# Near steps of 13 slots with four score pairs inside the convolution, one attention step less, and the final norm's weight awaited later

**Profile.** One profiled execution on the slowest core, in us unless ns is written; L12 is line 12 of the kernel. 1 busy time (PEld: TensorE's weight loads), 2 busy tenths in 40 slices (PEclk: granted clock), 3 DMA queues, 4 the chain that ended last, 5 costly groups with the idle time before them and its releaser, 6 DMA issues.

```text
span 1726.7 us, 53256 instructions; the slowest of 8 cores (1715.1 to 1726.7 us)
## 1 busy us (share of the span) xinstructions
PE 1482.2 (86%) x15728; PEld 1004.9 (58%) x15728; DVE 1225.1 (71%) x2959; ACT 1172.7 (68%) x2638; POOL 665.8 (39%) x839
## 2 busy tenths in 40 slices
PE   0598888898888898898888857699999999999995
PEld 0477777677777777777677733344444444444442
DVE  2467675457777777777777765588878888788873
ACT  4476666548788787888787764466666666666663
POOL 2011010012222222222222221477776777777774
PEclk9799999999999999999999977799999999999997
DMA  8789995337898999988977699567767776677753
GB/s 230 202 220 263 278 283 129 93 84 146 185 191 198 207 195 187 196 191 191 182 171 156 154 239 238 152 171 187 176 162 185 179 181 167 178 179 184 175 157 94
DMA packets 488916, 316.62 MB, mean 183 GB/s; under 512 B 417696, under 2 KB 424192, under 8 KB 487936
## 3 DMA queue, kind: packets, MB, share of 16 engines
q1 hardware_dynamic: 488640, 313.22, 76.7%
HBM read 139.60 MB, written 72.88 MB: 123 GB/s over the span
## 4 chain that ended last, share of the span: by engine, by line
PE 49%; issue 12%; ACT 10%; DVE 9%; DMA 9%; SPq 8%; POOL 1%; DVEq 1%; ACTq 0%; POOLq 0%
PE PJ L514 19%; PE PJ L1483 8%; PE PJ L1501 5%; PE QP L659 3%; PE QP L1542 3%; SPq L410 3%; ACT P L835 2%; PE QP L581 2%; DMA pT<-P 2%; DVE Lt L1691 2%; SPq L480 2%; DMA xf<-x 2%; PE QP L1529 1%; PE PX L681 1%; DMA stg<-w_in 1%
## 5 line engine op out<-in xcount | busy, mean ns | idle before, releaser
L514 PE MATMUL PJ<-hT,w_sb 128*128 128x256 bf16 x4128 | 495.8, 275 | 22.6 <-ACT xpad L802 9.7
L514 PEld LDWEIGHTS PJ<-hT,w_sb 128*128 128x128 bf16 x4128 | 399.8, 98 | 89.4 <-issue 31.5
L835 ACT ACTIVATE P<-LG,nm 128x384 bf16<-128x384 f32 (+1 forms) x512 | 306.9, 601 | 124.8 <-DVE nm L1084 110.4
L1084 DVE CUSTOM_DVE_ANT_0 LG<-QP,biasQ_sb,nsk 128x384 f32<-128x384 f32 (+1 forms) x512 | 290.8, 608 | 119.4 <-PE QP L659 114.8
L1501 PE MATMUL PJ<-wo,catT 128*128 128x512 bf16 x1024 | 245.1, 383 | 5.8 <-DMA catT<-catbf 5.8
L1483 PE MATMUL PJ<-wzg,hTc 128*128 128x512 bf16 x1024 | 246.6, 384 | 0.0
L1691 DVE SCALAR_TENSOR_TENSOR Lt<-QP,CBm 128x512 bf16<-128x512 f32 x256 | 175.7, 686 | 59.6 <-ACT QP L1602 50.3
L1501 PEld LDWEIGHTS PJ<-wo,catT 128*128 128x128 bf16 x1024 | 99.0, 98 | 119.9 <-issue 12.1
L1483 PEld LDWEIGHTS PJ<-wzg,hTc 128*128 128x128 bf16 x1024 | 98.5, 98 | 116.3 <-issue 11.5
L1602 ACT ACTIVATE QP<-QP 128x512 f32<-128x512 f32 x256 | 148.8, 582 | 15.9 <-PE QP L1542 15.8
L659 PE MATMUL QP<-KTz,QT 128*128 128x384 bf16 (+2 forms) x672 | 136.6, 293 | 19.2 <-DVE nm L1084 15.8
(11 more groups left out here) (159 smaller groups left out, 2970.6 us busy)
## 6 DMA issues: line engine op xcount, KB each, us to landing
xf<-x SPq DMA_DIRECT2D x64, 512.0 KB, 5.7
xr<-x SPq DMA_DIRECT2D x32, 512.0 KB, 5.2
out<-fin SPq DMA_DIRECT2D x32, 512.0 KB, 3.3
os<-ob SPq DMA_DIRECT2D x31, 512.0 KB, 5.3
oc<-os SPq DMA_DIRECT2D x31, 512.0 KB, 5.5
stg<-w_in SPq DMA_DIRECT2D x24, 512.0 KB, 6.4
xbcs<-xbcT SPq DMA_DIRECT2D x32, 384.0 KB, 3.1
xbc<-xbcs SPq DMA_DIRECT2D x32, 384.0 KB, 4.4
```

The costliest lines, as they stand in the source:

```text
L514: m = pe.matmul(out[:, c * 256:(c + 1) * 256].rearrange("p (a b) -> p a b", a=2), w_sb[:, kc, col + c * 128:col + (c + 1) * 128], hT[t % 3 ...
L835: ac.activation(P4[g % 3][:, (q % 2) * 2 + par, c0:384], LG[q % 4][:, par, c0:384], AF.Exp, scale=-1.0, bias=nm[m % 2][:, h:h + 1], accum_ ...
L1084: dv.tensor_tensor_reduce(out=LG[q % 4][:, par, c0:384], in0=QK[2 * (q % 2) + par][:, c0:384], in1=biasQ[:, h, c0:384], scale=-1.0, scalar ...
```

**Old kernel.**

| | before |
|---|---|
| median of 3 runs, us | 1731.38 (1730.57 to 1735.46) |
| profiled execution, its own time, us | 1727.83 |
| its span on the slowest core, us | 1726.7 (cores 1715.1 to 1726.7) |
| granted clock, cores | 0.960 to 0.970 |
| PE / PE weight loads / DVE busy, us | 1482.2 / 1004.9 / 1225.1 |
| ACT / POOL busy, us | 1172.7 / 665.8 |

**Reference program.**

```python
def hybrid_layer(x, ...):                       # x (4, 8192, 1024) float32
    h = rms_norm(x, norm_in_g)
    proj = jnp.einsum('bsd,de->bse', h, w_in)
    z, xbc, dt_raw, q, k, v, ga = jnp.split(proj, PROJ_SPLITS, axis=-1)
    xbc = depthwise_conv5(xbc, conv_w)          # five taps over the sequence
    xs, Bm, Cm = jnp.split(silu(xbc + conv_b), [1024, 1280], axis=-1)
    dt = softplus(dt_raw + dt_bias)             # 2 directions x 16 heads
    y = ssd_chunked(xh, dt_f, A_f, Bm, Cm) + rev(ssd_chunked(rev(xh), rev(dt_b), ...))
    y = y + d_skip * xh                         # scan state: 128 x 64 per head
    y_ssd = rms_norm(y * silu(z), ssd_norm_g)
    # 16 query heads, 4 key heads of 64; keys within 128 positions; T5 bias, sink
    o = windowed_gqa(qh, kh, vh, rel_bias, sink)
    y_attn = rms_norm(o * silu(ga), attn_norm_g)
    return x + jnp.einsum('bse,ed->bsd', jnp.concatenate([y_ssd, y_attn], -1), w_out)

def reference(x, ..., final_norm_g):
    return rms_norm(hybrid_layer(x, ...), final_norm_g)
```

**Change tried.** Near steps get 13 slots. k and v0, v1 are projected first, then the x blocks, then q. Twelve attention pairs start in slots 1 to 12 and the remaining four of a step's sixteen after the second and fourth convolution; their exponentials come in the first two slots of the next step. Attention starts with slot 1 of step 17. The convolutions of a near step go round two pairs of banks instead of three. The convolutions of step 31's tiles follow directly behind those of step 30's, and step 32, with 21 slots, holds the last 16 pairs and the last two backward states; there is no step 33. The slots of all smaller operations are given in tables. The early loads for the forward sweep start ten earlier in their own order, at the end of step 31. In the forward sweep, POOL awaits the final norm's weight (`s_fg`) ahead of its first multiplication by it, and not ahead of tile 0.

```diff
@@ -282,8 +281,8 @@
             return []
         if not haskv(t):
             return [(0, "dt")] + [(1 + s, "x%d" % b) for s, b in enumerate(xorder(t))]
-        p = [(s, "x%d" % b) for s, b in enumerate(xorder(t))]
-        p += [(6, "k"), (7, "v0"), (8, "v1")]
+        p = [(0, "k"), (1, "v0"), (2, "v1")]
+        p += [(3 + s, "x%d" % b) for s, b in enumerate(xorder(t))]
         if own(t):
             p += [(9 + b, "q%d" % b) for b in range(4)]
         return p
@@ -297,7 +296,8 @@
         if 1 <= t <= NS:
             for b in corder(t - 1):
                 ORD[t - 1, "c%d" % b] = len(ORD)
-                w = ((1, 2, 0) if t < NF - 1 else (0, 3, 1))[corder(t - 1).index(b) % 3]
+                ws = (1, 2, 0) if t < NF - 1 else (0, 3)
+                w = ws[corder(t - 1).index(b) % len(ws)]
                 CV[t - 1, "c%d" % b] = w, sum(v[0] == w for v in CV.values())
 
...
@@ -341,8 +337,73 @@
 
     NP = 8 * NTH
 
-    def pair(t, s):
-        return 16 * t + s - (16 * (NF + 1) + 8)
+    def att(t):
+
+        return NF + 1 <= t <= NS
+
+    def nslots(t):
+        return 21 if t == NS else 13
+
+    def qslot(t, s):
+
+        r = s if t == NS else s - 1
+        return [16 * (t - NF - 1) + r] if att(t) and 0 <= r < (16 if t == NS else 12) else []
+
+    def qconv(t):
+
+        return [16 * (t - NF - 1) + r for r in range(12, 16)] if att(t) and t < NS else []
+
+    def listed(t, s, n, before, now, last):
+
+        if not att(t):
+            return []
+        m = t - NF - 1
+        out = [n * (m - 1) + k for k, at in before.items() if at == s and m >= 1]
+        return out + [n * m + k for k, at in (last if t == NS else now).items() if at == s]
+
+    def pvslot(t, s):
+        return listed(t, s, 8, {4: 0, 5: 1, 6: 3, 7: 4}, {0: 7, 1: 8, 2: 10, 3: 11},
+                      {0: 8, 1: 10, 2: 12, 3: 14, 4: 16, 5: 17, 6: 18, 7: 19})
+
+    def ptslot(t, s):
+        return listed(t, s, 8, {6: 1, 7: 2}, {0: 4, 1: 6, 2: 8, 3: 10, 4: 12, 5: 13},
+                      {k: 3 + 2 * k for k in range(8)})
+
+    def oslot(t, s):
+        return listed(t, s, 4, {2: 2, 3: 6}, {0: 9, 1: 12}, {0: 11, 1: 15, 2: 18, 3: 20})
+
+    def snslot(t, s):
+        return listed(t, s, 4, {3: 0}, {0: 5, 1: 9, 2: 13}, {0: 5, 1: 9, 2: 13, 3: 16})
+
+    def esslot(t, s):
+        return listed(t, s, 4, {2: 0, 3: 2}, {0: 6, 1: 10}, {0: 6, 1: 10, 2: 14, 3: 17})
+
+    def dnslot(t, s):
+        return listed(t, s, 4, {2: 1, 3: 3}, {0: 8, 1: 11}, {0: 8, 1: 12, 2: 15, 3: 17})
+
+    def stslot(t, s):
+        return listed(t, s, 2, {1: 7}, {0: 13}, {0: 16})
+
+    def pslot(t, s):
+
+        before = [q for q in (qconv(t - 1) if att(t) else []) if (q - 12) % 16 // 2 == s]
+        return before + (qslot(t, s - 1) if s >= 1 else [])
+
+    def oconv(t):
+
+        return 0 if t <= NF else 4 * (min(t, NS - 1) - NF - 1) + 2
+
+    def owned(t):
+
+        out = [(t - 2, 0)] if own(t - 2) else []
+        return out + [(NS - 1, 7)] if t == NS else out
+
+    def lastconv(t):
+
+        return NS - 1 if t == NS else t - 2
+
+    def firstp(t):
+        return [n for s, n in punits(t) if n != "dt"][0]
 
     def att_tile(q):
         return NTH - 1 - q // 8
@@ -427,6 +488,13 @@
             sp.wait_ge(*freed(c, "c4"))
             sp.wait_ge(s_st, nst(c))
             sp.dma_start_transpose(out=Bt[u][:], in_=flat(xbcT[c % 2][:, u, 8:10, :])).then_inc(s_Bt[u], 16)
+
+    def sp_xst(c):
+        for n in lastc(c):
+            sp.wait_ge(*freed(c, n))
+        sp.wait_ge(s_xst, 32 * (c - NF))
+        for u in range(2):
+            sp.dma_start(out=xbc_d[tile_of(c, u)], in_=flat(xbcT[c % 2][:, u])).then_inc(s_xst, 16)
 
     def sp_backward():
         sp.dma_start(out=cf[:], in_=cf_d).then_inc(s_cf, 16)
...
-                for n in lastc(c):
-                    sp.wait_ge(*freed(c, n))
-                sp.wait_ge(s_xst, 32 * (c - NF))
-                for u in range(2):
-                    sp.dma_start(out=xbc_d[tile_of(c, u)], in_=flat(xbcT[c % 2][:, u])).then_inc(s_xst, 16)
+                sp_xst(c)
             if t < NS and own(t):
                 sp.wait_ge(s_hst, 32 * (t - NF))
                 for u in range(2):
@@ -460,40 +524,43 @@
                     sp.dma_start(out=hT_d[tile_of(t, u)], in_=flat(hT[t % 3][:, u])).then_inc(s_hst, 16)
             for k in list(wrange(t))[:6]:
                 sp_weight(k)
-            for s in range(16):
-                q = pair(t, s)
+            for s in range(nslots(t) + 1):
                 J = t - 1 - NF
                 if 0 <= J < NF and s == 1:
                     sp.wait_ge(s_wp, 4 * (J + 1))
                     sp.wait_ge(s_cst, 16 * J)
                     sp.dma_start_transpose(out=Wt[:], in_=flat(Wp[:])).then_inc(s_wT, 16)
-                if 0 <= J < NF and s == 8:
+                if 0 <= J < NF and s == 7:
                     i0 = tile_of(t - 1, 0)
                     sp.wait_ge(s_wT, 16 * (J + 1))
                     sp.dma_start(out=cs_d[i0:i0 + 2].rearrange("u p d s -> p u d s"),
                                  in_=Wt[:].rearrange("p (u d) s -> p u d s", u=2)).then_inc(s_cst, 16)
-                if q >= 3 and q % 2 == 1 and (q - 3) // 2 < NP // 2:
-                    g = (q - 3) // 2
+                for g in ptslot(t, s):
                     sp.wait_ge(s_pe, 4 * (g + 1))
                     if g >= 3:
                         sp.wait_ge(s_pv, g - 2)
                     sp.dma_start_transpose(out=pT[g % 3][:], in_=flat(P4[g % 3][:])).then_inc(s_pT[g % 3], 16)
-                if q >= 16 and q % 8 == 0 and q // 8 - 2 < NTH:
-                    m = q // 8 - 2
+                for m in stslot(t, s):
                     i = NTH - 1 - m
                     sp.wait_ge(s_o, 2 * (m + 1))
                     sp.dma_start(out=o_d[i], in_=flat(ob[m % 2][:])).then_inc(s_od[m % 2], 16)
-                if c >= NF and s in (2, 5):
-                    n = 2 * (c - NF) + (0 if s == 2 else 1)
-                    sp.wait_ge(s_Sc, n + 1)
-                    sp.dma_start(out=S_d[tile_of(c, 1 if s == 2 else 0)], in_=Sbf[n % 2][:]).then_inc(s_Sd[n % 2], 16)
-                if s == 6 and t + 2 < NS:
+                for cc, s0 in owned(t):
+                    if s - s0 in (3, 6):
+                        u = 1 if s - s0 == 3 else 0
+                        n = 2 * (cc - NF) + 1 - u
+                        sp.wait_ge(s_Sc, n + 1)
+                        sp.dma_start(out=S_d[tile_of(cc, u)], in_=Sbf[n % 2][:]).then_inc(s_Sd[n % 2], 16)
+                if s == (6 if t < NF - 1 else 13) and t + 2 < NS:
                     sp_hT(t + 2, 0)
                     sp_hT(t + 2, 1)
-                if s == 7 and t + 3 < NS:
+                if s == (7 if t < NF - 1 else 13) and t + 3 < NS:
                     sp_x(t + 3)
-                if t >= NS:
-                    sp_early(16 * (t - NS) + s)
+                if t == NS:
+                    if s == 2:
+                        sp_xst(NS - 1)
+                    if s == 7:
+                        sp_Bt(NS - 1)
+                    sp_early(10 + s)
             for k in wrange(t):
                 if k not in list(wrange(t))[:6]:
                     sp_weight(k)
@@ -502,8 +569,11 @@
             for k in list(wrange(t))[-4:]:
                 if k >= W1:
                     sp_wstore(k)
-            if 1 <= t <= NS:
+            if 1 <= t < NS:
                 sp_Bt(t - 1)
+            if t == NS - 1:
+                for n in range(10):
+                    sp_early(n)
 
 
     def pe_fm(t, name, col, nb):
...
@@ -551,19 +621,17 @@
     def pe_conv(c, b):
         w, before = CV[c, "c%d" % b]
         pe.wait_ge(s_cf2[w], before)
-        q = min(NP, max(0, pair(c + 1, 15)))
         if w == 0:
             for s, n in punits(c + 1)[-2:]:
                 pe.wait_ge(*freed(c + 1, n))
         elif w == 1:
             pe.wait_ge(s_XX, max(0, 2 * c))
-            pe.wait_ge(s_nm, 2 * q)
         elif w == 2:
             pe.wait_ge(s_Sa, max(0, nst(c - 1) + 2 if c >= 1 else 0))
         else:
-            pe.wait_ge(s_o, pvs(pair(c + 1, 15)) // 2)
+            pe.wait_ge(s_o, oconv(c + 1))
             pe.wait_ge(s_dd, min(NS, c + 2))
-            pe.wait_ge(s_Sa, nst(c))
+            pe.wait_ge(s_Sa, nst(c if c + 1 < NS else c - 1))
         if c + 1 == NS:
             pe.wait_ge(s_halo, 4 * c + 1)
         else:
...
@@ -642,7 +722,9 @@
         i, j = att_tile(q), q % 8
         t = NS - 1 - i // 2
         if q == 0:
-            pe.wait_ge(s_Sa, 2 * NF)
+            pe.wait_ge(s_Sa, 2 * (NF - 1))
+            for w in (1, 2):
+                pe.wait_ge(s_cf2[w], convs_on(NS - 1, w))
         if j == 0:
             for tt in near(i):
                 pe.wait_ge(*freed(tt, "k"))
@@ -690,8 +772,12 @@
             if t == 1:
                 pe.wait_ge(s_dc, 2)
                 pe.wait_ge(s_bw, 7)
-            for b in corder(t - 1):
+            qs = qconv(t)
+            for k, b in enumerate(corder(t - 1)):
```

(188 more changed lines are left out.)

9 lines of the change are left out of this document (3 added, 6 removed).

**Effect.** The edit cost 1.7% of the run time.

| | before | after |
|---|---|---|
| median of 4 runs, us | 1732.54 (1730.57 to 1735.46) | 1762.26 (1758.2 to 1765.11) |
| ratio after / before | | 1.0167, 95% interval 1.0145 to 1.0189 |
| span of the slowest core, us | 1726.7 | 1761.4 |
| granted clock, cores | 0.960 to 0.970 | 0.955 to 0.961 |
| PE / DVE / ACT busy, us | 1482.2 / 1225.1 / 1172.7 | 1493.1 / 1224.2 / 1171.6 |

What follows compares the result with a forecast made beforehand. Step bound close on several sides: PE busy 37.8 of 43 us, ACT 35.4, DVE 32.7, DMA engines at 0.91. Terms -39 + 4 - 11 - 10 = -56 us on 1731 gave 1675 us, range 1648 to 1706.

Steps and rivals of the forecast that it cites:

- Near steps: The 14 steps with attention between ACT's table loads at 401.63 and 993.49 us: from 42.3 to 39.5 us each.
- the 11.9 us: From a step's last projection to the next step's first: three slots of pairs, then six convolutions; to shrink to 7 to 8.
- the term of 39 us: Saving over the 14 steps with attention, 14 x 2.8 us, after ACT and the transposes' queue give some back.
- The way to slower that was named: Transposes' queue and DMA engines at 0.91 stall the shorter order: steps of 45 us, 1755 us; chance of slower 0.03.
- its sum has +7: A term in the slower case's sum, 1731 + 14 x 2.7 + 7 - 21 = 1755 us, given without explanation.
- Step 17: The step that takes 35.6 us with 8 pairs; with 16 it was to cost 4 us more.
- Behind step 31: From 993.49 us to the forward sweep's first exponential: 73.5 us to 62, 11 less, with 16 pairs instead of 24.
- The norm's weight: In the first forward tile ACT idled 10.4 us while POOL awaited this weight; awaiting it two tiles later saves about 10.

**Why the prediction was wrong.**

**The main cause.** Near steps were forecast to fall from 42.3 to 39.5 us and rose to 46.0, which over 14 steps is +51.7 us instead of -39. The kernel became 1.7% slower (1762.26 us against 1732.54) because PE stood idle 4.5 us a step for two kinds of transposes, and then ran at half its clock for a while. Over the 14 steps these waits rose from 2.2 to 62.5 us and PE's busy time by 15 us, while its other idle time fell by 24 us, which is the gain that the change was made for. In one step of the profile, two waits of 2.05 and 3.46 us were followed by a projection of 3.62 us instead of 1.91, and the granted clock over five steps was 0.93, against 0.99 before. The transposes were late because SP issues all transfers from one queue, in the order of its program: those of the probabilities came 4.7 us after their data was ready in that step. The change had put the transposes of h and the loads of x at the end of the step, in front of those that PE needs first in the next step, and had PE take the last products of a step's attention, which need the last transposes of probabilities, in slots 3 and 4 of the next step. With the two transposes of h (3.4 us of issue) alone moved behind those of the probabilities, the kernel took 1711.25 us and a step 42.20; with the queue untouched and those two products one slot later it took 1713.61 us and a step 42.02. Each of these undoes the whole loss in the steps.

**The step that failed.** The forecast said that the 11.9 us between the last projection of a step and the first of the next would shrink to 7 to 8, and that 2.8 us of it would be kept. They shrank to 8.5. What failed is the term of 39 us: beyond the remark that ACT and the transposes' queue would give some of the gain back, nothing was put down for the 13 slots themselves. They were left at their 30.9 us, and took 38.9 in the step looked at. The slots were counted by each engine's work, and no row was put beside the question of when each transpose is issued and what stands ahead of it. The profile after shows the trap well: over five near steps every engine's busy share fell and so did the DMA share, from 0.91 to 0.84. That points to waiting, and not to too much work.

**The way to slower that was named.** The forecast also named a rival: the transposes' queue and DMA engines at 0.91 would stall the shorter order, at 45 us a step and 1755 us in all. It came at 46.0 and 1762. The rival was given a chance of 0.03, "since no engine gets more work", and that argument doesn't reach waits caused by order. The cause inside the rival was half right, and its closeness is in part luck: 45 us a step was not worked out from a wait, and its sum has +7, for which it gives no reason, where the forecast's own has +4. It was the order in the queue, and not how much the DMA engines can carry: with the transposes of h moved, the same transfers went by in steps of 42.2 us instead of 46.0, at a DMA share of 0.90 instead of 0.83 over the 14 steps. And with each transpose of probabilities halved, in a kernel already free of PE's waits for transfers, the share fell from 0.95 to 0.73 and the step stayed at 41.6 us.

**How much was there to gain.** With both repairs made (the transposes of h moved and the products two slots later) PE waits for no transfer, and the shortest steps are 40.98 us. Of such a step 9.7 us lie between the last projection's end and the next step's first, where PE waits 2.3 us for the first silu behind ACT's last exponentials and its table load, and the remaining 31.3 us are the slots. So the forecast's 39.5 was too low by 1.5 us even with the order repaired: the stretch between the steps had been put at 7 to 8 us. On the average of 14 steps that kernel took 41.58 us, only 0.7 less than the 42.28 of before. PE's idle time in them is 66 us, as against 68 before: its waits for DVE's outputs and maxima (19.4 and 14.6 us) are gone, but those for silus grew from 19.1 to 37.5 us, and 12.0 and 9.0 us of waiting for DVE's input to the state's products and for ACT's copies of q came in. What would take it below 41 us was not tried.

**Step 17.** It was to cost 4 us more, for eight more pairs; measured +2.5 us.

**Behind step 31.** With eight pairs less, the stretch up to the forward sweep was forecast to fall from 73.5 us to 62. It fell to 68.3, so 5.2 us came and not 11. The transposes have a part in it: in the kernel with both repairs, halving those of the probabilities brought it from 69.7 to 60.9 us. What the early weight loads cost there was not tried. In 44 us of this stretch after, the DMA share was 1.05 and PE's granted clock 0.65:

```profile
1057.00:1101.00 44.00, 23.60 (x191) 13.50 (x191) 28.94 (x86) 25.70 (x90) 13.45 (x18) 0.65 1.05 251
```

**The norm's weight.** Awaiting it two tiles later was to give 10 us. This edit alone, in the kernel before, made it 9 us faster (a ratio of 0.9948), and from the forward sweep's first exponential to the end its trace has 649.5 us, and the changed kernel's 650.3, against 659.7 before. That term was right.

The sum: -39 + 4 - 11 - 10 = -56 was forecast. Measured between the two profiled cores were +51.7 + 2.5 - 5.2 - 9.5, and -4.9 ahead of step 17 that is spread between executions; rounded, they are the +34.7 us of the spans. The first term alone turned the sign.

**What to carry to other kernels.**

When a loop is made tighter by moving work, write out the in-order queue of the transfers too, with the issue time of each from the trace (here 1.2 to 2.7 us for a transpose, 0.3 to 1.4 for a copy), and check each transfer that an engine awaits against the slot that awaits it. When a kernel gets slower while all its busy shares fall, as here, look for a wait that comes back in each period: the chain of waits shows it (here the queue, the landing of one transpose, and PE). Two cheap experiments settled it here, one that issues the late transfer earlier and one that uses it later.

The Trainium skill, "DMA: Bandwidth & Descriptors", section "Silent corruption: two transposing streams in flight at once", says that transposes issued from two engines' streams must not be in flight together on a core. No run here tried a second queue, so reordering within one is what these runs show.

**What the runs showed of the hardware.**

- Waits of PE cost more than their length. Behind 2.05 and 3.46 us of waiting, with 2.7 us of work between them, the next 16 matmuls took 3.62 us instead of 1.91; the granted clock was 0.50 from 789.4 to 794.3 us and 1.00 from 795.8 on. With the last products one slot later and nothing else changed, the waits for transposes fell by 2.9 us a step, in a window of five to six near steps, and PE's busy time by another 2.4 us at a clock of 1.00 instead of 0.93.
- A transpose took SP's queue 1.2 to 2.7 us to issue, and less than half of that went away when it was cut to half its blocks: the two transposes of probabilities at a step's start mostly took 3.1 to 3.5 us together, against 4.0 to 5.3 whole, and a later single one mostly 1.2 us against 1.5. The DMA engines' share fell from 0.95 to 0.73.
- A DMA share of 0.95 in the near steps was no limit: the step kept its 41.6 us when it fell to 0.73. In the stretch behind step 31, where it was 1.00 in the same kernel, less to transpose did shorten the time, from 69.7 to 60.9 us.
